# Difference attention in the even mixer: maps blended on VectorE before the division, sub-norm weights applied after the turn, its groups placed anew among the weight pieces

## What was changed

The exponentials of the two maps are no longer each divided by their sums. VectorE forms s0 + c s1 with c = -lambda times the first map's sum over the second map's, head by head with a column as scalar, and the first map's sum is divided out after the values, in the factor of the root mean square and the last multiply. GpSimd has no part in it. The sub-norm weights, as a 125th row of the small gains that are turned at the start and times (1 - lambda_init) there, are applied when the turned output is split into halves, in the ScalarE copy and in the VectorE subtraction, not on O. The order is changed too: on TensorE the first group's maps are turned and weighed one piece later, the second group keeps its places, the third is turned and weighed one piece earlier, and the output is turned one and two pieces earlier; on VectorE each blend stands one piece later than the divisions did or in the same piece, the first one behind the second group's scores, the first normalisation follows the third group's scores, and the turned output is split one and two pieces earlier.

```diff
         self.cst = sb("cst", [P, CONST_N])
-        self.gcol = sb("gcol", [P, 124])
-        self.rows = sb("rows", [124, P])
+        self.gcol = sb("gcol", [P, 125])
+        self.rows = sb("rows", [125, P])
         self.st = sb("st", [P, 1600])
...
         self.evg, self.lamp = (small[:, 256 * i:256 * i + 256].rearrange("p (a b) -> p a b", a=4) for i in range(2))
-        self.sublng = sb("sublng", [P, 128])
         self.fbias = sb("fbias", [8, 1])
...
         pe.wait_ge(*S.rows.at(0))
-        T.transpose(banks[4][:, 0:124], K.rows[:, :], K.cst[0:124, 0:124]).then_inc(*S.turned.done("rows"))
+        T.transpose(banks[4][:, 0:125], K.rows[:, :], K.cst[0:125, 0:125]).then_inc(*S.turned.done("rows"))
         free[4] = (S.copied_d.at("gains"),)
...
             if heads[-1] == 3:
-                free[7] = (S.weighed.at(("eB", t, "raw")),)
+                free[7] = (S.weighed.at(("eB", t)),)
 
...
 
-        def out_b():
-            out_turn("eB", 512, K.O, lambda t, g: S.weighed.at(("eB", t)))
+        def out_b(g):
+            out_turn("eB", 512, K.O, lambda t, g: S.weighed.at(("eB", t)), (g,))
 
...
         decay_turn()
-        gemm("ak", *headed("ak"), None, {1: lambda: diff_score(1), 2: lambda: prob_turn("eB", 0, 4), 3: lambda: diff_weigh(0)})
+        gemm("ak", *headed("ak"), None, {1: lambda: diff_score(1), 3: lambda: prob_turn("eB", 0, 4)})
         head_turn("aq")
-        gemm("av", *copied("av"), None, {0: lambda: diff_score(2), 1: lambda: prob_turn("eB", 1, 4), 2: lambda: diff_weigh(1)})
+        gemm("av", *copied("av"), None, {0: lambda: (diff_weigh(0), diff_score(2)), 1: lambda: prob_turn("eB", 1, 4),
+                                         2: lambda: diff_weigh(1), 3: lambda: prob_turn("eB", 2, 4)})
         head_turn("ak")
-        gemm("kv01", *headed("kv01"), None, {0: lambda: (prob_turn("eB", 2, 4), score_a(0)), 1: lambda: diff_weigh(2),
-                                             2: lambda: (score_a(1), turn_a(0)), 3: lambda: score_a(2)})
-        gemm("kv02", *copied("kv02"), None, {0: lambda: (weigh_a(0), score_a(3), turn_a(1)),
-                                             1: lambda: (weigh_a(1), score_a(4), turn_a(2)),
-                                             2: lambda: (out_b(), score_a(5), turn_a(3)), 3: lambda: (weigh_a(2), turn_a(4))})
+        gemm("kv01", *headed("kv01"), None, {0: lambda: (diff_weigh(2), score_a(0)), 2: lambda: (score_a(1), turn_a(0)),
+                                             3: lambda: score_a(2)})
+        gemm("kv02", *copied("kv02"), None, {0: lambda: (weigh_a(0), score_a(3), turn_a(1), out_b(0)),
+                                             1: lambda: (weigh_a(1), score_a(4), turn_a(2), out_b(1)),
+                                             2: lambda: (score_a(5), turn_a(3)), 3: lambda: (weigh_a(2), turn_a(4))})
         head_turn("kv01")
...
 
-    def out_halves(name, k0, groups=(0, 1)):
+    def out_halves(name, k0, groups=(0, 1), gain=None):
         for g in groups:
             act.wait_ge(*S.turned.at(("o", name, g)))
-            E.activation(flat(K.oT, k0 + 2 * g, 2)[0], banks[K.place["o", name, g]][:, :], ACT.Copy).then_inc(*S.ahi.done(("o", name, g)))
+            if gain:
+                act.wait_ge(*S.copied_d.at("subln"))
+            E.activation(flat(K.oT, k0 + 2 * g, 2)[0], banks[K.place["o", name, g]][:, :], ACT.Copy,
+                         scale=K.gain(gain) if gain else 1.0).then_inc(*S.ahi.done(("o", name, g)))
 
...
                 diff_exps(1)
-            elif p == 3:
+        for p in pieces("av"):
+            if p == 0:
                 probs("eB", 0)
-        for p in pieces("av"):
-            if p == 0:
-                diff_square(0, 0)
                 head_copy("aq", K.qT, 0, [K.gain(120)])
...
             elif p == 1:
+                diff_square(0, 0)
                 diff_exps(2)
...
             if p == 0:
+                probs("eB", 2)
                 head_copy("ak", K.kT, 0, [K.gain(121)])
...
             elif p == 1:
-                probs("eB", 2)
+                diff_square(1, 2)
                 item_exps("eA", 0)
-            elif p == 2:
-                diff_square(1, 2)
             elif p == 3:
...
                 probs("eA", 1)
+                out_halves("eB", 4, (0,), 124)
                 item_exps("eA", 3)
...
                 probs("eA", 2)
+                out_halves("eB", 4, (1,), 124)
                 item_exps("eA", 4)
             elif p == 3:
-                out_halves("eB", 4)
                 probs("eA", 3)
...
                           (108, 112, D["d_skip_2"].rearrange("l (k p) -> (l k) p", p=P)),
-                          (112, 120, D["x_qk_gains"].rearrange("l i (k p) -> (l i k) p", p=P))):
+                          (112, 120, D["x_qk_gains"].rearrange("l i (k p) -> (l i k) p", p=P)),
+                          (124, 125, D["even_subln_gain"])):
             E.dma_start(K.rows[a:b, :], src).then_inc(*S.rows.done(0, step=16))
...
 
-    def out_lows(name, k0, groups=(0, 1)):
+    def out_lows(name, k0, groups=(0, 1), gain=None):
         for g in groups:
+            if gain:
+                hi, lo = flat(K.oT, k0 + 2 * g, 2)
+                dve.wait_ge(*S.ahi.at(("o", name, g)))
+                V.scalar_tensor_tensor(out=lo, in0=banks[K.place["o", name, g]][:, :], scalar=K.gain(gain), in1=hi.bitcast(F32),
+                                       op0=ALU.mult, op1=ALU.subtract).then_inc(*S.alo.done(("o", name, g)))
+                continue
             low_halves(K.oT, k0 + 2 * g, banks[K.place["o", name, g]][:, :], ("o", name, g))
...
         dve.wait_ge(*S.turned.at("rows"))
-        V.tensor_copy(K.gcol[:, :], banks[4][:, 0:124]).then_inc(*S.copied_d.done("gains"))
+        V.tensor_copy(K.gcol[:, :], banks[4][:, 0:125]).then_inc(*S.copied_d.done("gains"))
+        dve.wait_ge(*S.copied_d.at("gains"))
+        V.tensor_scalar(K.gain(124), K.gain(124), 1.0 - LAM_INIT, None, ALU.mult).then_inc(*S.copied_d.done("subln"))
 
...
 
-        def diff_scale(i):
+        def blend(i):
+
             t, heads = DIFF_ITEMS[i]
             nh, nk = len(heads), P * (t + 1)
+            s0, s1 = (K.Sb[(2 * i + j) % 4][:, 0:nh * nk].rearrange("p (h k) -> p h k", h=nh) for j in range(2))
+            c = K.stat(("rc", "eB", i), nh)
             for j in range(2):
-                s3 = K.Sb[(2 * i + j) % 4][:, 0:nh * nk].rearrange("p (h k) -> p h k", h=nh)
-                rc = K.stat(("rc", "eB", i, j), nh)
                 dve.wait_ge(*S.exped.at(("eB", (i, j))))
-                V.reciprocal(rc, K.stat(("sum", "eB", i, j), nh)).then_inc(*S.dve_own.done())
+            V.reciprocal(c, K.stat(("sum", "eB", i, 1), nh)).then_inc(*S.dve_own.done())
+            before()
+            V.scalar_tensor_tensor(out=c, in0=c, scalar=K.stat("nl", 1), in1=K.stat(("sum", "eB", i, 0), nh), op0=ALU.mult,
+                                   op1=ALU.mult).then_inc(*S.dve_own.done())
+            before()
+            for h in range(nh):
+                ins = V.scalar_tensor_tensor(out=s0[:, h, :], in0=s1[:, h, :], scalar=c[:, h:h + 1], in1=s0[:, h, :], op0=ALU.mult,
+                                             op1=ALU.add)
+            ins.then_inc(*S.blended.done(i))
+
+        def diff_weighed(t):
+
+            ss, rc = K.stat(("ds", t), 4), K.stat(("r0", t), 4)
+            items = [i for i in range(3) if DIFF_ITEMS[i][0] == t]
+            for i in items:
+                heads = DIFF_ITEMS[i][1]
+                V.reciprocal(rc[:, heads[0]:heads[-1] + 1], K.stat(("sum", "eB", i, 0), len(heads))).then_inc(*S.dve_own.done())
+            dve.wait_ge(*S.squared.at(("eB", t)))
+            V.tensor_reduce(ss, K.O[:, t, 512:1024].rearrange("p (h d) -> p h d", h=4), AX, ALU.add).then_inc(*S.dve_own.done())
+            for _ in range(2):
                 before()
-                if j:
-                    V.tensor_scalar(rc, rc, K.stat("nl", 1), None, ALU.mult).then_inc(*S.dve_own.done())
-                    before()
-                V.tensor_tensor(s3, s3, rc.unsqueeze(2).to_broadcast([P, nh, nk]), ALU.mult).then_inc(*S.recip.done(("eB", i, j)))
-
-        def diff_weighed(t):
-            o3 = K.O[:, t, 512:1024].rearrange("p (h d) -> p h d", h=4)
-            ss = K.stat(("ds", t), 4)
-            dve.wait_ge(*S.squared.at(("eB", t)))
-            V.tensor_reduce(ss, o3, AX, ALU.add).then_inc(*S.dve_own.done())
+                V.tensor_tensor(ss, ss, rc, ALU.mult).then_inc(*S.dve_own.done())
             rs = mean_rsqrt(("eB", t), ss, 4, 128)
             before()
-            V.tensor_tensor(o3, banks[7][:, :].rearrange("p (h d) -> p h d", h=4), rs.unsqueeze(2).to_broadcast([P, 4, P]),
-                            ALU.mult).then_inc(*S.weighed.done(("eB", t, "raw")))
-            dve.wait_ge(*S.weighed.latest())
-            V.tensor_tensor(o3, o3, K.sublng[:, :].unsqueeze(1).to_broadcast([P, 4, P]), ALU.mult).then_inc(*S.dve_own.done())
```

(30 more changed lines are left out.)

## The computation

```python
def differential_attention(q, k, v, lam):
    ...
        s = jnp.einsum('bqhjd,bkhjd->bhjqk', q[:, qs:qe], k[:, :qe],
                       preferred_element_type=jnp.float32) * scale
        allowed = (jnp.arange(qs, qe)[:, None] // CHUNK) >= (jnp.arange(qe)[None, :] // CHUNK)
        p = jax.nn.softmax(jnp.where(allowed, s, -jnp.inf), axis=-1)
        p = (p[:, :, 0] - lam * p[:, :, 1]).astype(v.dtype)
        outs.append(jnp.einsum('bhqk,bkhe->bqhe', p, v[:, :qe]))
    return jnp.concatenate(outs, axis=1)

def even_mixer(...):
    ...
    b_out = differential_attention(bq, bk, bv, lam)
    b_out = (rms_norm(b_out, subln_gain) * (1.0 - lambda_init)).reshape(bsz, seq, B_WIDTH)
    return jnp.concatenate([a_out, b_out], axis=-1) @ w_out
```

## The kernel as it stood

| | |
|---|---|
| time, median of 3 runs | 1714.62 us (1712.22 to 1715.07) |
| the profiled execution | 1713.81 us, span 1712.4 us |
| TensorE busy | 1663.8 us (97%) |
| VectorE busy | 1119.8 us (65%) |
| ScalarE busy | 851.1 us (50%) |
| GpSimd busy | 256.2 us (15%) |

### Profiler output for the unedited kernel

How to read it: one execution, slowest core, us unless ns; L and a number is a source line. 1 busy time by engine, 2 the same in 40 slices (tenths; PEclk the granted TensorE clock), 3 DMA queues, 4 the chain that set the end, 5 groups by cost and what they waited for, 6 DMA issues and landing times.

```text
span 1712.4 us, 21316 instructions
## 1 busy us (share of the span) xinstructions
PE 1663.8 (97%) x8135; PEld 1379.5 (81%) x8135; DVE 1119.8 (65%) x1754; ACT 851.1 (50%) x1290; POOL 256.2 (15%) x353
## 2 busy tenths in 40 slices
PE   7999998889999999999999999999999999999997
PEld 6888876678888888888889888888889778778886
DVE  5766788757565556555686675655568886765555
ACT  5554545445454545444555555544444445554443
POOL 2499614000000000000000000000034332100000
PEclk9999998999999999999999999999999999999999
DMA  8566654334355555656654453555574434555552
GB/s 274 183 210 209 214 159 157 122 103 158 123 184 185 180 188 175 191 187 185 199 172 145 151 170 111 184 185 186 188 239 139 131 115 136 177 179 185 185 184 98
DMA packets 185238, 293.11 MB, mean 171 GB/s; under 512 B 13502, under 2 KB 106208, under 8 KB 184240
## 3 DMA queue, kind: packets, MB, share of 16 engines
q1 hardware_dynamic: 180544, 275.33, 50.3%
q0 software_dynamic: 4400, 16.35, 3.1%
q10 hardware_dynamic: 192, 0.06, 0.0%
HBM read 286.19 MB, written 5.25 MB: 170 GB/s over the span
## 4 chain that ended last, share of the span: by engine, by line
PE 86%; DVE 8%; ACT 3%; issue 1%; POOL 1%; DMA 0%; SPq 0%; ACTq 0%; DVEq 0%; POOLq 0%
PE b L422 26%; PE b L424 26%; PE b L423 25%; DVE wlo L1510 2%; ACT whi L1009 2%; PE b L575 2%; PE b L487 1%; PE b L551 1%; PE b L782 1%; PE b L538 1%; PE b L798 1%; PE b L523 1%; PE b L919 1%; PE b L497 1%; DVE x L1707 1%
## 5 line engine op out<-in xcount | busy, mean ns | idle before, releaser
L1510 DVE TENSOR_TENSOR wlo<-raw,whi 128x1024 fp32r<-128x1024 f32 x522 | 654.7, 1256 | 483.3 <-ACT whi L1009 482.3
L1009 ACT ACTIVATE whi<-raw 128x1024 fp32r<-128x1024 f32 x522 | 549.8, 1055 | 597.6 <-PE b L424 594.2
L422 PE MATMUL b<-whi,hT 128*128 128x512 f32 (+1 forms) x1184 | 470.9, 398 | 4.7 <-DVE wlo L1510 2.0
L424 PE MATMUL b<-whi,hT 128*128 128x512 f32 (+1 forms) x1184 | 460.4, 389 | 0.0
L423 PE MATMUL b<-wlo,hT 128*128 128x512 f32 (+1 forms) x1184 | 460.1, 389 | 0.0
L422 PEld LDWEIGHTS b<-whi,hT 128*128 128x128 f32 x1184 | 224.0, 189 | 58.6 <-issue 9.7
L422 PE MATMUL b<-whi,oT 128*128 128x512 f32 x672 | 265.0, 394 | 0.5 <-ACT R L1441 0.3
L424 PE MATMUL b<-whi,oT 128*128 128x512 f32 x672 | 261.9, 390 | 0.0
L424 PEld LDWEIGHTS b<-whi,hT 128*128 128x128 f32 x1184 | 223.8, 189 | 47.0
L423 PE MATMUL b<-wlo,oT 128*128 128x512 f32 x672 | 261.6, 389 | 0.0
L423 PEld LDWEIGHTS b<-wlo,hT 128*128 128x128 f32 x1184 | 224.3, 189 | 42.5 <-issue 0.5
(11 more groups left out here) (297 smaller groups left out, 1778.8 us busy)
## 6 DMA issues: line engine op xcount, KB each, us to landing
raw<-in_ffn_w_in SPq DMA_DIRECT2D x352, 256.0 KB, 3.0
raw<-in_ffn_w_out SPq DMA_DIRECT2D x88, 512.0 KB, 3.3
raw<-in_w_ff SPq DMA_DIRECT2D x64, 512.0 KB, 3.4
raw<-in_w_in SPq DMA_DIRECT2D x40, 512.0 KB, 3.6
raw<-in_x_w_kv SPq DMA_DIRECT2D x32, 512.0 KB, 3.6
raw<-in_even_w_in SPq DMA_DIRECT2D x24, 512.0 KB, 4.2
raw<-in_odd_w_in SPq DMA_DIRECT2D x24, 512.0 KB, 3.8
raw<-in_x_w_q SPq DMA_DIRECT2D x16, 512.0 KB, 3.9
```

The lines of the kernel that those rows point to most:

```text
L422: T.matmul(out, ah, bh, start=start, stop=False, skip_group_check=skip)
L424: return T.matmul(out, al, bh, start=False, stop=stop, skip_group_check=skip)
L1009: E.activation(K.whi[j % NSPLIT][:, 0:n], K.raw[j % NRAW][:, 0:n], ACT.Copy).then_inc(*S.whi.done(j))
L1510: V.tensor_tensor(K.wlo[j % NSPLIT][:, 0:n], K.raw[j % NRAW][:, 0:n], K.whi[j % NSPLIT][:, 0:n].bitcast(F32), ALU.subtract).then_inc(*S.wl ...
```

## Forecast, written ahead of the run

The prediction took TensorE to bound the kernel nearly everywhere, so only its idle time counts. Gains of 1.7 + 3 + 3, about 7.7 us, gave 1707 us, range 1700 to 1714.

## On the chip

About level: a run takes 0.22% less time than it did.

| | before | after |
|---|---|---|
| time, median of 15 runs each | 1713.54 us (1712.22 to 1715.07) | 1709.82 us (1707.74 to 1711.73) |
| profiled execution, span | 1712.4 us | 1706.3 us |
| TensorE busy | 1663.8 us | 1660.5 us |
| VectorE busy | 1119.8 us | 1118.5 us |
| GpSimd busy | 256.2 us | 250.1 us |

The ratio is 0.9978 (95% interval 0.997 to 0.9986): 3.7 us or 0.22% faster.

The account below looks back on a forecast made before the run.

Parts of the forecast that it names:

- The first wait: In the even mixer, TensorE idles 8.1 us for GpSimd's sum of the first maps; forecast net gain about 1.7 us.
- The second wait: Even mixer, 6.4 us idle for the second group's copied maps: mostly goes, new one at av's end, gain about 3 us.
- The third wait: Even mixer, 4.3 us idle for a bank the attention output's low half frees late: bank becomes free, gain 3 us.
- the fear that exponentials would end the wait instead: At the output's bank: exponentials may set the wait's end, so 3 us counted of 4.3 us and some 2 us slow clock.
- Nothing behind the stretch takes the gain back: Behind the even mixer's three waits: TensorE is the limit there, so the sum of about 7.7 us stays.
- The rival outcome: Later groups only move the waits: TensorE waits at ends of ak and av, about 1719 us; chance of slower 0.07.

## Review

### Why the direction was right and the size half of the forecast

The forecast was 1707 us, 7.6 us under the 1714.62 us of that time; measured were 1709.82 us against 1713.54, so 3.7 us. The main cause of the gain is the earlier split of the attention output. Put alone into the kernel before, it made 1706.56 us, 6.2 us faster than that kernel beside it (ratio 0.9966, 0.9954 to 0.9979); the changed kernel with the split put back took 1713.47 us, ratio 1.0005 (0.9996 to 1.0014). So the rest of the change gave nothing that stands out of the noise. The main cause of the shortfall is that GpSimd's six additions of 128x1024, no longer parted by its blends, ran back to back ahead of the first blend on VectorE and held VectorE up for 8.7 us there, against 3.7 us before.

Step by step:

- **The first wait, forecast to give 1.7 us: wrong, and this is the step that failed.** The forecast priced the blend as standing behind a weight split (1.2 us) and two passes of scores (2.7 us), with GpSimd's 2.12 us gone, and so saw the maps ready about 1 us later, near 287.6 us. TensorE began to turn them at 293.64 us, after an idle stretch of 11.5 us instead of 8.1. The forecast took GpSimd's removal from the blend as pure saving and did not ask what GpSimd would do instead: its additions moved up. VectorE's 16-column operations, 0.18 us each, took 1.75 to 2.25 us beside them, and a weight split 3.37 us in place of 1.22. The profile before already had the sign, two such operations of 1.88 and 2.20 us beside two additions. With the additions left out of both kernels the wait was 4.4 us in the kernel before and 2.8 in the changed one, 1.6 us less: the price of the order was right, and the missing term was GpSimd. By TensorE's positions av began 2.05 us later in after. Of that 1.05 us was there already from the start of the program, so this stretch lost 1.0 us, and about 2 us if one counts that 1.05 us of weighing (L720) had moved behind it.
- **The second wait, forecast to go, with a new one at the end of av and about 3 us gained: right.** The 6.4 us for the second group's copied maps became 1.4 us, for the first group's weighed output to leave its bank; a wait of 2.2 us for the third blend came at the end of av. From the first matmul of av to the turn of the ak heads TensorE took 22.85 us before and 19.62 after, 3.2 us less, although the first group's weighing (1.05 us) and the third group's turn (0.6 us) had moved into this stretch. Work for work it gained nearly 5 us, more than the forecast.
- **The third wait, forecast to give 3 us: the mechanism was right, the size too small.** The wait of 4.3 us for the bank went with the 1.1 us one ahead of it, and the fear that exponentials would end the wait instead did not come true: what came were 0.9 and 0.5 us, for VectorE's scores. Between the turns of the ak and kv01 heads TensorE took 45.49 us before and 40.19 after, 5.3 us less; about 0.6 us of it is the third group's turn, which had moved out. With the split put back into the changed kernel the stretch took 45.03 us, and with the split alone in the kernel before 39.55 us.
- **The start, not in the sum.** The 125th row of small gains is one more transfer that TensorE's first turn of them awaits: that wait was 1.4 us before and 2.1 after in the profiled runs, and the second piece's matmuls began 1.05 us later. In the profiled executions of all four kernels with the row that wait was 2.1 to 3.9 us, in the three without it 1.1 to 1.7. No run took this part alone, so its price stays open.
- **Nothing behind the stretch takes the gain back: right.** 6.48 us ahead at the turn of the kv01 heads, 6.1 us at the end.
- **The rival outcome, blends queued behind scores with two more waits on TensorE, for 1719 us.** Its first half came, by another mechanism: a longer wait at the end of ak and a new one at the end of av. It did not decide, as the bank's wait went.

The profiled execution of after is its fastest. Its steps add up to 6.1 us, so the second and third stretch made up for most of what the first fell short, and that the forecast of 7.6 us came as near as this is in part luck. Where the median execution loses the other 2 us or so is not shown. What is known is that the hold-up changes between executions: in the profiled one of the changed kernel with the split put back the additions began 3.6 us earlier, VectorE was held for 10.9 us ahead of the first blend, and the first wait was 13.7 us.

That the long first wait is GpSimd's doing and not the order's is shown three times. Without the additions the kernel after took 1698.26 us and the kernel before 1706.47, 8.2 us apart, near the 7.6 us of the forecast, where with them they stand 3.7 apart: the additions took some 4.5 us of what the change was worth. With the whole work kept and only the additions' start moved behind the third blend, the kernel took 1701.26 us, 12.0 us under the kernel before beside it (ratio 0.9929, 0.9912 to 0.9945), and the first wait was again 2.8 us. And in the timeline of the changed kernel each of the four small operations held up ends within 0.05 us of the end of an addition.

The Trainium skill, "SBUF — State Buffer", section "Who interferes with whom", says that a VectorE instruction with two SBUF inputs contends with a GpSimd instruction that reads SBUF, and that one with at most one SBUF input outside the two-port modes does not. It calls the pair of ports that the two engines share an exclusive lock, and says that the order of issue decides who blocks. This case's trace agrees: the weight split with both inputs in SBUF took 3.37 us beside the additions, and the scores' pass with one input in PSUM took its usual 0.68 us beside one (289.36 us). GpSimd was held in turn: the addition that met the weight split, already running, took 2.87 us instead of 1.89. The two operations that were held in the kernel before (1.88 and 2.20 us) read one tensor in SBUF each, so only the exception for the two-port modes could cover them; no run here shows in which mode they ran.

### What to carry to other kernels

When work leaves an engine, ask what that engine will run in the freed time and beside whom. Before the change is made, its sign can be read from the trace: operations that take ten times as long as others of their form and end where a GpSimd operation ends. Put GpSimd's long passes over SBUF where TensorE is not waiting for VectorE: one added wait brought the changed kernel from 3.7 us to 12.0 us under the kernel before, more than the change itself had. And look for the small reordering inside a larger change: turning and splitting the output one and two pieces earlier, so that its bank comes free, was worth 6.2 us alone.

### What the runs showed of the hardware

- Tiny VectorE operations can take twelve times their usual time beside GpSimd additions (2.25 us against 0.18), and this shows as a busy VectorE, not as a wait: from 280 to 300 us VectorE counted 19.62 of 20 us busy in after. A share of busy time hides it; the duration of single operations shows it.
- After the idle 11.5 us TensorE's granted clock was 0.50 from 293 to 297 us, which is 1.2 GHz, with matmuls of 0.43 us; from about 297.3 us they took 0.23 us, as at 2.4 GHz.
